# Value tiles of a head group projected between that group's own attention steps

## The edit

The order of the projection tiles is now a list, `FILL`: ahead of the first step only q, k and the first tile of v of group 0; during the steps of group H the other v tiles of group H itself, with the q and k tiles of the next group between them, and the next group's first v tile last. Group 5 projects five v tiles of its own during its steps. The projections of groups 0 to 4 are spread over 23 of the 24 steps, those in group 5 over 20. The operations on the weight blocks are tied to tiles by three tables, `SCALE` (the factor on VectorE, and `w_hi` on ScalarE), `LOW` (`w_low`) and `LARGEST` (the search for the maximum). The value product of each 128-token tile waits for the v tiles that it reads.

```diff
-        NPT = [2 * 2 * NSP + len(value_tiles(H // 2)) // 2 for H in range(6)]
-        PT0 = [sum(NPT[:H]) for H in range(7)]
+        NQK = 2 * 2 * NSP
+        NVT = [len(value_tiles(H // 2)) // 2 for H in range(6)]
         STEPS = NT * 2
         NSTEP = 6 * STEPS
-        MIX = [[(H, m) for m in range(n * NPT[H] // STEPS, (n + 1) * NPT[H] // STEPS)] if H < 6 else []
-               for H in range(1, 7) for n in range(STEPS)]
-        PARTS = [[(H, u // KD, u % KD) for u in range(n * KD * NPT[H] // STEPS, (n + 1) * KD * NPT[H] // STEPS)] if H < 6 else []
-                 for H in range(1, 7) for n in range(STEPS)]
+
+        def filler(H):
+
+            late = [(H, NQK + i) for i in range(1, NVT[H])]
+            if H == 5:
+                return late
+            ahead = [(H + 1, m) for m in range(NQK)]
+            every = (1, 2, 2, 1, 2, 1) if NVT[H] == 7 else (1, 2, 2, 2, 2)
+            out = []
+            for tile, n in zip(late, every):
+                out += [tile] + ahead[:n]
+                ahead = ahead[n:]
+            return out + ahead + [(H + 1, NQK)]
+
+        FILL = [[(0, m) for m in range(NQK + 1)]] + [filler(H) for H in range(6)]
+        TILES = [tile for group in FILL for tile in group]
+        SEQ = {tile: n for n, tile in enumerate(TILES)}
+        SPREAD = [STEPS - 1] * 5 + [STEPS - 4]
+
+        def shared(H, n, per):
+
+            k, w = len(FILL[H + 1]) * per, SPREAD[H]
+            return range(n * k // w, (n + 1) * k // w) if n < w else range(0)
+
+        MIX = [[FILL[H + 1][m] for m in shared(H, n, 1)] for H in range(6) for n in range(STEPS)]
+        PARTS = [[FILL[H + 1][u // KD] + (u % KD,) for u in shared(H, n, KD)] for H in range(6) for n in range(STEPS)]
...
+        V_BLOCK = [NB_U + 3 * H + 2 for H in range(6)]
+        SCALE, LOW, LARGEST = {}, {}, {}
+        SCALE[0, 0], LOW[0, 1], LARGEST[0, 2] = V_BLOCK[0], V_BLOCK[0], V_BLOCK[0] + 1
+        SCALE[FILL[0][-1]] = V_BLOCK[0] + 1
+        for H in range(5):
+            group = FILL[H + 1]
+            done = max(n for n, tile in enumerate(group) if tile[0] == H) + 1
+            q, k, v = V_BLOCK[H] + 1, V_BLOCK[H] + 2, V_BLOCK[H] + 3
+            LOW[group[0]] = q
+            LARGEST[group[1]] = k
+            SCALE[group[3]] = LOW[group[4]] = k
+            LARGEST[group[6]] = v
+            SCALE[group[done]], LOW[group[done + 1]] = v, v
+            if v + 1 < PREPARED:
+                LARGEST[group[done + 2]], SCALE[group[-1]] = v + 1, v + 1
+
         def prepare(H, m, scale=None, low=None, largest=None):
 
 
-            _, i, b = ptile(H, m)
-            if i == 0 and scale and b + 2 < PREPARED:
-                scale(b + 2)
-            if i == 1 and low and b + 2 < PREPARED:
-                low(b + 2)
-            if i == 2 and largest and b + 3 < PREPARED:
-                largest(b + 3)
+            for table, act_on in ((SCALE, scale), (LOW, low), (LARGEST, largest)):
+                if act_on and (H, m) in table:
+                    act_on(table[H, m])
...
-                if i == 0 and u == 0:
+                if u == 0:
                     pe.wait_ge(S["w_lo"], b + 1)
...
                 if N % STEPS == 0:
-                    pe.wait_ge(S["a_evac"], PT0[H] + 4 * NSP)
+                    pe.wait_ge(S["a_evac"], SEQ[H, NQK - 1] + 1)
...
                 vs = windows(g, t)[3]
-                if N % STEPS == 0:
-                    pe.wait_ge(S["a_evac"], PT0[H + 1])
+                if h == 0:
+                    pe.wait_ge(S["a_evac"], SEQ[H, NQK + max(vs) // 2] + 1)
```

More of the change, by code:

```diff
@@ L592, in wait_block_used @@
                 H, kind = (b - NB_U) // 3, (b - NB_U) % 3
-                eng.wait_ge(S["a_ready"], PT0[H] + (2 * NSP * (kind + 1) if kind < 2 else NPT[H]))
+                eng.wait_ge(S["a_ready"], SEQ[H, 2 * NSP * (kind + 1) - 1 if kind < 2 else NQK + NVT[H] - 1] + 1)
             else:
@@ L708, in _ @@
                 w_load(sp, b)
-            sp.wait_ge(S["a_ready"], PT0[6])
+            sp.wait_ge(S["a_ready"], len(TILES))
             sp.wait_ge(S["a_ov"], NSTEP)
@@ L851, in _ @@
             load_bias(1)
-            for m in range(NPT[0]):
-                prepare(0, m, largest=lambda b: w_allmax(pool, b))
+            for tile in FILL[0]:
+                prepare(*tile, largest=lambda b: w_allmax(pool, b))
             for N in range(NSTEP + 2):
@@ L1011, in project @@
                 kind, i, b = ptile(H, m)
-                n = PT0[H] + m
-                if i == 0 and u == 0:
+                n = SEQ[H, m]
+                if u == 0:
                     pe.wait_ge(S["w_lo"], b + 1)
@@ L1074, in value @@
                 mm.then_inc(S["a_ov"], 1)
-            for m in range(NPT[0]):
+            for tile in FILL[0]:
                 for u in range(KD):
-                    project(0, m, u)
+                    project(*tile, u)
             score_pair(0)
@@ L1342, in evacuate @@
                 kind, i, b = ptile(H, m)
-                n, g = PT0[H] + m, H // 2
+                n, g = SEQ[H, m], H // 2
                 src = ps[:, n % 2, :]
@@ L1388, in result @@
                 act.activation(ot[n % 3][:, 0:HW], ps[:, 6 + n % 2, 0:HW], ACT.Copy).then_inc(S["a_oevac"], 1)
-            for m in range(NPT[0]):
-                evacuate(0, m)
+            for tile in FILL[0]:
+                evacuate(*tile)
             prob(0)
@@ L1633, in look_ahead @@
                 prepare(H, m, lambda b: w_power(dve, chain, settle, b), lambda b: w_low(dve, b), lambda b: w_max(dve, b))
-            for m in range(NPT[0]):
-                look_ahead(0, m)
+            for tile in FILL[0]:
+                look_ahead(*tile)
             scored(0)
```

## The program it belongs to

```python
def _layer(x, rel_bias, pre_g, post_g, w_in, ...):
    hn = _rms_norm(x, pre_g)
    proj = jnp.einsum('bsd,de->bse', hn, w_in)
    q, k, v, gate_a, u_hy, gate_h, merge = jnp.split(proj, _split_points(), axis=-1)
    ...
    for g, (window, dilation) in enumerate(((128, 1), (512, 4), (2048, 16))):
        o_g, lse_g = _dilated_window_attention(q[:, :, g], k[:, :, g], v[:, :, g], rel_bias[...], window, dilation)
    ...

def _dilated_window_attention(q, k, v, bias_table, window, dilation):
    ...
    logits = jnp.einsum('brnqhd,brnkhd->brnhqk', qb, kb) * (hd ** -0.5) + bias
    logits = jnp.where(valid[:, None], logits, NEG_INF)
    m = jnp.max(logits, axis=-1, keepdims=True)
    p = jnp.exp(logits - m)
    den = jnp.sum(p, axis=-1)
    o = jnp.einsum('brnhqk,brnkhd->brnqhd', p, vb) / jnp.swapaxes(den, -1, -2)[..., None]
```

## Where the time went without the edit

| | |
|---|---|
| time, median of 3 | 3078.79 us (3078.02 to 3083.07) |
| the profiled execution | 3084.93 us, span 3083.1 us |
| TensorE busy | 2902.9 us (94% of the span) |
| VectorE, ScalarE busy | 1331.0 us (43%), 762.0 us (25%) |
| TensorE's clock granted, mean | 0.967 |
| all products of L943 | 1545.0 us |
| `w_hi`, L632, ScalarE | 48 of 2001 ns |
| `w_low`, L658, VectorE | 48 of 2348 ns |

### Profiler output for the unedited kernel

One profiled execution on the slowest core, in us unless ns is written; L12 is line 12 of the kernel. 1 busy time (PEld: TensorE's weight loads), 2 busy tenths in 40 slices (PEclk: granted clock), 3 DMA queues, 4 the chain that ended last, 5 costly groups with the idle time before them and its releaser, 6 DMA issues.

```text
span 3083.1 us, 35371 instructions
## 1 busy us (share of the span) xinstructions
PE 2902.9 (94%) x14364; PEld 1760.7 (57%) x14364; DVE 1331.0 (43%) x2073; ACT 762.0 (25%) x1552; POOL 375.7 (12%) x597
## 2 busy tenths in 40 slices
PE   5999999999999999699999999977589999999988
PEld 2444446575857667577777777444344444444477
DVE  5444331233333321355555555777574123122243
ACT  4333221344344433311111111111152112100132
POOL 0000000000000000222222222222110000000000
PEclk8999999999999999599999999999799999999999
DMA  6522230011111000401111111310451031000022
GB/s 214 192 80 87 79 113 29 21 39 51 37 39 49 27 20 19 178 16 33 33 60 60 33 38 54 100 38 14 161 163 59 21 130 35 21 28 28 28 90 83
DMA packets 105602, 200.16 MB, mean 65 GB/s; under 512 B 4951, under 2 KB 79951, under 8 KB 104928
## 3 DMA queue, kind: packets, MB, share of 16 engines
q1 hardware_dynamic: 90112, 123.05, 12.5%
q0 software_dynamic: 15184, 68.56, 5.9%
q10 hardware_dynamic: 144, 6.29, 0.6%
HBM read 149.55 MB, written 54.62 MB: 66 GB/s over the span
## 4 chain that ended last, share of the span: by engine, by line
PE 86%; issue 6%; DVE 3%; POOL 2%; ACT 1%; DMA 1%; SPq 0%; DVEq 0%; POOLq 0%; ACTq 0%
PE ps L943 48%; PE ps L1110 14%; PE ps L1218 8%; PE ps L1175 6%; PE ps L1072 3%; PE ps L1044 2%; PE ps L1057 2%; PE ps L1105 1%; POOL mem L879 1%; POOL mem L891 1%; POOL mem L892 1%; POOL mem L878 0%; PE ps L1194 0%; DVE mem L1525 0%; ACT mem L1372 0%
## 5 line engine op out<-in xcount | busy, mean ns | idle before, releaser
L943 PE MATMUL ps<-mem 128*128 128x512 f16 (+1 forms) x8448 | 1545.0, 343 | 44.5 <-DVE mem L658 33.6
L943 PEld LDWEIGHTS ps<-mem 128*128 128x128 f16 x8448 | 844.5, 103 | 709.5 <-issue 67.2
L1110 PE MATMUL ps<-mem 128*128 128x256 f32 (+1 forms) x2096 | 534.3, 414 | 26.9 <-DVE mem L1773 20.1
L1110 PEld LDWEIGHTS ps<-mem 128*128 128x128 f32 x2096 | 398.7, 192 | 172.8 <-issue 103.3
L1623 DVE TENSOR_TENSOR mem<-ps,mem 128x512 f32<-128x512 f32 (+2 forms) x144 | 79.7, 553 | 443.5 <-PE ps L1044 352.0
L1175 PE MATMUL ps<-mem 128*128 128x256 f32 (+1 forms) x768 | 252.2, 489 | 6.0 <-DVE mem L1773 6.0
L1218 PE MATMUL ps<-mem 128*128 128x512 f32 x576 | 249.9, 592 | 0.9 <-DVE mem L1842 0.9
L1175 PEld LDWEIGHTS ps<-mem 128*128 128x128 f32 x768 | 146.0, 192 | 105.8 <-issue 86.6
L1218 PEld LDWEIGHTS ps<-mem 128*128 128x128 f32 x576 | 109.4, 190 | 133.4 <-issue 130.1
L1380 ACT ACTIVATE mem<-ps 128x512 f32<-128x512 f32 (+1 forms) x144 | 72.6, 504 | 412.3 <-PE ps L1057 412.3
L632 ACT ACTIVATE mem<-mem 128x2048 f16<-128x2048 f32 x48 | 96.1, 2001 | 286.2 <-DVE mem L651 246.1
(11 more groups left out here) (151 smaller groups left out, 2242.7 us busy)
## 6 DMA issues: line engine op xcount, KB each, us to landing
mem<-in_w_in SPq DMA_DIRECT2D x44, 1024.0 KB, 5.3
s_uc<-mem POOLq DMA_DIRECT2D x24, 768.5 KB, 3.9
mem<-s_uc SPq DMA_DIRECT2D x18, 1024.0 KB, 6.2
s_og<-mem POOLq DMA_DIRECT2D x72, 132.0 KB, 2.0
mem<-s_og POOLq DMA_DIRECT2D x12, 792.0 KB, 5.1
mem<-c_dec SPq DMA_DIRECT2D x8, 1152.0 KB, 5.8
s_hn<-mem POOLq DMA_DIRECT2D x1, 6912.0 KB, 19.6
mem<-s_hn SPq DMA_DIRECT2D x3, 2304.0 KB, 19.1
```

Source lines behind the costliest of these rows:

```text
L943: mm = pe.matmul(out, lhs(a, k), rhs(b, k), start=(k == 0 and x == 0), stop=(k == KD - 1 and x == 2))
L1110: mm = pe.matmul(out, ftab[:, P * tab:P * tab + P], a[:, comp, width * c:width * c + width], start=(x == 0), stop=(x == len(terms) - 1))
```

## Expected

TensorE was taken as busy without a break in groups 0 to 4, so projections there cost full length. Terms -27.3 + 2 + 19.9 + 12.5 + 7 = +14 us gave 3093 us, 8 times in 10 between 3068 and 3108 us.

## Timing with the edit

The kernel now needs 0.94% more time.

The changed kernel takes 3109.48 us (median of 4, 3108.93 to 3111.24) against 3079.22 us for the kernel before (3078.02 to 3083.07): slower, with a ratio of 1.0094 and a 95% interval of 1.0078 to 1.011, that is 24 to 34 us. The profiled executions have spans of 3107.1 and 3083.1 us, a difference of 24.0 us; that one of before was, with 3084.93 us, above the timed ones, so the two traces hold some 24 of the 30 us.

What follows compares the result with a forecast made beforehand.

Steps and rivals of the forecast that it cites:

- forecast sum of +14 us: Whole kernel: -27.3 us of moved tiles, +2 group 5, +19.9 group-end waits, +12.5 clock dips, +7 w_low, giving 3093 us.
- waits for `w_low`: Second step of five groups: w_low of q stands behind two score evictions; 1 to 2 us each, 7 us.
- slower products behind waits: After the waits at five group ends: clock dips, 18 products in 6.55 us instead of 4.05; 12.5 us in all.
- What was gained: Six v tiles leave the head, 32.7 us; groups 0 to 4 get one more, so 27.3 us go; group 5 adds 2.
- Waits at the group ends: Bare last step of groups 0 to 4: four waits of 4.4 us behind w_hi, a fifth about 2.3 without it.
- The other side: Group ends: short waits, no clock dip, as ScalarE and VectorE run ahead; 3064 us; faster by over 0.2% given 0.23.

## Review

### Why the prediction had the right direction and cause, but half the size

**The cause.** The changed kernel is slower, by 30 us (3109.48 for 3079.22), because TensorE, which had waited for only 3.2 us in the first five head groups, now waits there for 39.2 us and goes at the lower clock behind many of these waits: the preparation of the next group's q weights falls where no projection covers it, in the last step of a group, which has no projections any more, and in the second step of each of these groups. With that preparation put one tile earlier and nothing else changed the kernel took 3077.55 us, 31.9 us less; with projections put back into the last step of a group and nothing else changed 3076.66 us, 32.8 us less; with both 3061.99 us, 47.5 us less, and 18.5 us faster than the kernel before. The two gains overlap, since either one shortens the wait at the end of a group.

**What failed.** Two terms of the forecast sum of +14 us. The waits for `w_low` were put at 7 us and measured 11.3 us, and projections waiting for ScalarE to empty their bank were put at nothing and measured 4.4 us. The slower products behind waits were put too low by 1.6 us, and partly in the wrong places. About 6 us of the measured 30 us are in neither term, and their place is not known.

**What was gained: right.** The prediction took 32.7 us off the head for six v tiles and put one tile of 5.45 us back into groups 0 to 4. The head became 35.1 us shorter. 1.7 us of that lay already ahead of the last projections before the attention steps (they start at 440.8 us for 442.6), where the changed kernel and its variants, the same up to there, range from 440.8 to 443.0 us. It gave group 5, which ran at half clock, 2 us for five more tiles: 54.4 us for 53.0, at clock 1.00 for 0.50. The idle half of that stage did absorb 27 us of products.

**Waits at the group ends: right.** Forecast were four of 4.4 us and one of 2.3 us, 19.9 us, from one step of the kernel before, where `w_hi` (2.00 us) stood ahead of the exponential and 4.05 us of projections hid all but 0.34 us of it. Measured were 4.40, 4.28, 4.94, 4.19 and 1.42 us, 19.2 us. ScalarE worked through the factor's wait, `w_hi`, an eviction and then the exponential in the order of its program. The Trainium skill, in "PSUM — Partial Sum Buffer", section "Engine vs sequencer instructions", states that ScalarE's and VectorE's queues are strictly first in, first out. By that rule an exponential that is ready can't pass a `w_hi`, and this trace agrees: the maximum that the exponential needs was there at 665.71 us (665.02 + 0.69), and the exponential started at 668.78.

**Waits for w_low: the mis-sized term.** The prediction gave 1 to 2 us in each of five groups, 7 us. They measured 2.34, 2.34, 2.34, 2.34 and 1.94 us, 11.3 us. The chain was read rightly: two score evictions and two maxima (2.7 us), then `w_low` (2.3 us), against a turn, a value product and two units of projection (2.7 us). By these lengths the wait is about 2.3 us; the "1 to 2" had no row behind it. With the preparation one tile earlier all five are gone.

**Clock: right in kind, its places partly wrong.** Forecast were five stretches of half clock behind the five group ends, 2.5 us each, 12.5 us. Measured were seven behind new waits, 14.1 us: four behind the group ends (9.0 us, none behind the fifth, whose wait was 1.42 us) and three behind the `w_low` waits of groups 0, 1 and 2 (5.1 us; 15 products in 5.10 us, 3.41 us with the wait filled). That the total came near is in part luck. With products put into the waits, so that TensorE didn't stand still but no turn came earlier, all seven are gone and the kernel took 3094.57 us, 14.9 us less; in the traces 1.4 us of that stand behind the first turn, whose wait was not filled, and are luck of the execution. The Trainium skill, in "TensorE: Matmul & The Clock Gate", section "Why this matters for your kernels", advises against longer gaps between bursts of products, so that throughput doesn't drop in the middle of a kernel. This trace agrees for its four waits of over 4 us, with a mean clock of 0.69 over the 7 us behind the one of 4.40 us; but waits of 1.40 to 2.40 us, shorter than the gaps that the section warns of, were followed by slower products in some cases too.

**Not seen at all: waits for an eviction.** In each of the five groups one projection waits for ScalarE to empty its bank, because another `w_hi`, that of the v block, stands ahead of the eviction: 1.39, 1.39, 0.46, 0.46 and 0.70 us, 4.4 us. Such waits didn't occur in these groups before. No run moved this `w_hi` alone, so that its cause is read from the order of ScalarE's rows (2.00 us from 639.49, the eviction at 641.40, the products at 642.21). Of waits of 0.25 to 0.34 us there are five now and was one before, 1.1 us more.

**The sum.** Against the forecast of 14 us, these terms add: `w_low` 4.3, eviction 4.4, clock 1.6, small waits 1.1, the part behind group 5 0.9, and 2.8 us of longer busy time in groups 0 to 4 that are not assigned; the head gives back 2.4, the slower products behind the first turn, 2.9 us before and 1.4 us after, 1.5, the group ends 0.7 and group 5 0.6. That makes 24 us, the difference of the two traces. The other 6 us to the 30 of the medians are not assigned: the profiled execution of before was 3084.93 us, and where it lost against its median isn't known. The stretches ahead of those last projections and behind group 5 don't show it, since they lie within 2.2 us of those of the other traces; the slower products behind the first turn, absent in three of the six traces, can be at most 2.9 us of it. With the 24 us alone the time would lie near 3103 us, inside the range of 3068 to 3108; the 6 us took the measured 3109.5 us out of it.

**The other side.** The strongest case for faster was that ScalarE and VectorE would run ahead and hide the preparation, at 3064 us. In this order they didn't. The kernel with both placements mended reached 3061.99 us: that is about what the change is worth without its side effects.

### What to carry to other kernels

When work that fills a bound engine is redistributed, look at the steps that end up without filler, and at what the other engines must do in them: here a 2 us `w_hi` that had been free under 4 us of projections cost 4.2 to 4.9 us four times over. Measure such a wait in the old trace as the time from the end of the engine's other work to the start of the next step, filler left out; that gave 4.4 us before the change was built. Then count each operation that is tied to the moved tiles, one by one, and use the length that the rows give without rounding it down, with the lowered clock behind it.

### What the runs showed of the hardware

- A wait costs more than its length. The first wait behind a group end (4.40 us) was followed by a turn of 1.11 us for 0.66, a value product of 1.81 for 1.00 and 36 products in 5.02 us for 4.09: 2.2 us more. In all, 36 us of new waits came with about 14 us of slower products.
- Products whose results are thrown away made the kernel 14.9 us faster (3094.57 for 3109.48), about 13 to 14 us of it since they kept the clock at 2.4 GHz.
- A wait of 1.4 to 3 us is followed by half clock only sometimes. The wait ahead of the first turn, 2.8 us long in all kernels, was followed by a turn of 1.11 or 1.12 us in the kernel before, in the changed one and in the one with both edits, and by one of 0.66 us in the other three. In the kernel with the last step filled one wait of 2.40 us was followed by 15 products in 5.10 us, and the next one, of 2.40 us too, by 12 in 2.76, which is full speed. In the kernel with the preparation one tile earlier a wait of 1.40 us was followed by 36 products in 5.39 us instead of 4.09, and one of 1.49 us by none that were slower. The four waits of over 4 us in the changed kernel were all followed by slower products.
